# An fp32 two-layer block on one core: a bank wait in the output gemm, the order of row chunks before the up gemm, and an early root table

**Trace summary.** One profiled execution on the slowest core, in us unless ns is written; L12 is line 12 of the kernel. 1 busy time (PEld: TensorE's weight loads), 2 busy tenths in 40 slices (PEclk: granted clock), 3 DMA queues, 4 the chain that ended last, 5 costly groups with the idle time before them and its releaser, 6 DMA issues.

```text
span 3340.3 us, 62930 instructions
## 1 busy us (share of the span) xinstructions
PE 3253.6 (97%) x24420; PEld 3111.4 (93%) x24420; DVE 2095.3 (63%) x2399; ACT 1549.6 (46%) x1933; POOL 432.5 (13%) x420
## 2 busy tenths in 40 slices
PE   6999999999999999999999999999999899999998
PEld 6898889999999999999999999999997889999897
DVE  7788887755555555866775666545554655555555
ACT  4444445554344345346763555544344433434343
POOL 3443443300000000512540000000000000000000
PEclk8999999999999999999999999999999999999999
DMA  6444444555555555454555444555555455555554
GB/s 227 149 157 148 154 145 146 187 183 182 179 180 184 175 182 177 156 190 164 184 189 179 163 151 145 183 176 195 177 184 180 139 189 189 186 190 185 190 186 153
DMA packets 169331, 582.68 MB, mean 174 GB/s; under 512 B 19104, under 2 KB 20896, under 8 KB 168928
## 3 DMA queue, kind: packets, MB, share of 16 engines
q1 hardware_dynamic: 160272, 558.16, 51.0%
q0 software_dynamic: 3696, 12.85, 1.2%
q10 hardware_dynamic: 5216, 9.64, 0.8%
HBM read 573.23 MB, written 7.34 MB: 174 GB/s over the span
## 4 chain that ended last, share of the span: by engine, by line
PE 87%; DVE 8%; ACT 2%; issue 2%; ACTq 0%; DVEq 0%; DMA 0%; SPq 0%
PE gemm_psum L367 22%; PE gemm_psum L368 22%; PE gemm_psum L369 22%; PE gemm_psum L337 4%; PE gemm_psum L339 4%; PE gemm_psum L338 4%; DVE weights_lo L1241 3%; PE gemm_psum L361 1%; PE gemm_psum L362 1%; PE gemm_psum L363 1%; ACT weights_hi L759 1%; PE bank_b L379 1%; DVE projections L1529 0%; PE bank_s L612 0%; PE bank_b L633 0%
## 5 line engine op out<-in xcount | busy, mean ns | idle before, releaser
L1241 DVE TENSOR_TENSOR weights_lo<-weights,weights_hi 128x1024 fp32r<-128x1024 f32 (+2 forms) x1104 | 1341.2, 1228 | 972.1 <-ACT weights_hi L759 966.7
L759 ACT ACTIVATE weights_hi<-weights 128x1024 fp32r<-128x1024 f32 (+2 forms) x1104 | 1109.4, 1018 | 1361.0 <-PE gemm_psum L369 970.3
L367 PE MATMUL gemm_psum<-x_hi,weights_hi 128*128 128x256 f32 x4864 | 1391.8, 286 | 36.1 <-DVE weights_lo L1241 34.2
L368 PE MATMUL gemm_psum<-x_lo,weights_hi 128*128 128x256 f32 x4864 | 1380.6, 284 | 0.0
L369 PE MATMUL gemm_psum<-x_hi,weights_lo 128*128 128x256 f32 x4864 | 1380.1, 284 | 0.0
L367 PEld LDWEIGHTS gemm_psum<-x_hi,weights_hi 128*128 128x128 f32 x4864 | 937.5, 193 | 47.9 <-issue 22.9
L368 PEld LDWEIGHTS gemm_psum<-x_lo,weights_hi 128*128 128x128 f32 x4864 | 937.8, 193 | 1.0
L369 PEld LDWEIGHTS gemm_psum<-x_hi,weights_lo 128*128 128x128 f32 x4864 | 937.7, 193 | 0.0
L367 PE MATMUL gemm_psum<-u_hi,weights_hi 128*128 128x256 f32 x1856 | 535.4, 288 | 17.5 <-DVE weights_lo L1241 15.1
L368 PE MATMUL gemm_psum<-u_lo,weights_hi 128*128 128x256 f32 x1856 | 525.8, 283 | 0.0
L369 PE MATMUL gemm_psum<-u_hi,weights_lo 128*128 128x256 f32 x1856 | 525.6, 283 | 0.0
(11 more groups left out here) (373 smaller groups left out, 2913.9 us busy)
## 6 DMA issues: line engine op xcount, KB each, us to landing
weights<-in_w_branch SPq DMA_DIRECT2D x192, 512.0 KB, 3.3
weights<-in_w_gu SPq DMA_DIRECT2D x176, 512.0 KB, 3.3
weights<-in_w_up SPq DMA_DIRECT2D x128, 512.0 KB, 3.4
weights<-in_w_down SPq DMA_DIRECT2D x128, 512.0 KB, 3.4
weights<-in_w_dn SPq DMA_DIRECT2D x64, 512.0 KB, 3.3
weights<-in_w_in_qk SPq DMA_DIRECT2D x32, 512.0 KB, 3.3
weights<-in_w_mem_k SPq DMA_DIRECT2D x32, 512.0 KB, 3.6
weights<-in_w_mem_v SPq DMA_DIRECT2D x32, 512.0 KB, 3.6
```

Of the source, the lines that this page charges most:

```text
L367: pe.matmul(o, wh, xh[:, kk, :], start=first, stop=False)
L368: pe.matmul(o, wh, xl[:, kk, :], start=False, stop=False)
L759: act.activation(HI[:, j % RING, 0:g.kt * GC], RAW[:, j % RING, 0:g.kt * GC], ACT.Copy)\
L1241: dve.tensor_tensor(LO[:, j % RING, cols], RAW[:, j % RING, cols], HI[:, j % RING, cols].bitcast(f32), ALU.subtract).then_inc(lo_done, 1)
```

**Starting point.**

| what | before |
|---|---|
| time, median of 3 | 3341.37 us (3340.8 to 3343.22) |
| profiled execution, its own time | 3341.99 us |
| span of its records | 3340.3 us |
| TensorE matmul busy | 3253.6 us, 97% |
| VectorE, ScalarE busy | 2095.3 us (63%), 1549.6 us (46%) |
| granted TensorE clock over the run | 0.993 |
| granted clock, 2600 to 2602 us and 2604 to 2606 us | 1.00 and 0.50 |
| last matmul of the output gemm starts | 2590.87 us |

**Reference program.**

```python
def rmsnorm(x, g):
    xf = x.astype(jnp.float32)
    var = jnp.mean(xf * xf, axis=-1, keepdims=True)
    return (xf * lax.rsqrt(var + EPS) * g.astype(jnp.float32)).astype(x.dtype)
...
    x = x + rmsnorm(merged @ w_out, norm_mix_post)
    hm = rmsnorm(x, norm_mlp_pre)
    u = jnp.square(jax.nn.relu(hm @ w_up))
    x = x + rmsnorm(u @ w_down, norm_mlp_post)
```

**Modification.** The output gemm's third and fourth body wait for the squares of the body before the last, not of the last one. The mix makes three chunks before the first `x_lo` and transposes the third into gemm banks 2 and 3, all ahead of piece 0; `z_row` moves from piece 6 to 7 and the first eviction of the up gemm from slot 3 to 4. A small root is put in slot 4 of the last `out2` body. In the last down gemm the squares take row tile 0 first. The last residual sum and the stores go in eight parts.

```diff
+        last_rows = [GP[:, 2 + n, :].rearrange("p (a t) -> p a t", a=2) for n in range(2)]
+        sum_banks = [(bank_a, bank_s), (bank_b, bank_y), last_rows, (bank_a, bank_s)]
...
-            for n in range(4):
+            for n in range(8):
                 sp.wait_ge(x_final, n + 1)
-                half = slice(D // 2 * (n % 2), D // 2 * (n % 2) + D // 2)
-                sp.dma_start(out[:, n // 2, half], h_rows[:, n // 2, half]).then_inc(stored[n], 16)
+                cols = slice(512 * (n % 4), 512 * (n % 4) + 512)
+                sp.dma_start(out[:, n // 4, cols], h_rows[:, n // 4, cols]).then_inc(stored[n], 16)
...
                     if squared:
-                        pe.wait_ge(y_sq, squared + 2 * b() - 2)
+                        pe.wait_ge(y_sq, 2 * b() - 2)
...
-                    rows(out2, b, j, x, squared=0 if b() < 2 else 2)
+                    rows(out2, b, j, x, squared=True)
...
                 pe.wait_ge(z_done, c + 1)
-                if c >= 2:
-                    pe.wait_ge(pre_lo, c - 1)
+                if c == 3:
+                    pe.wait_ge(pre_lo, 1)
...
                                 pe.wait_ge(y_sq, 8)
-                                sum_turned(0)
-                                sum_turned(1)
-                            if j in (1, 2):
-                                sum_turned(j + 1)
+                                pe.wait_ge(evac[1], up.first)
+                                for c in range(3):
+                                    sum_turned(c)
+                            if j == 1:
+                                sum_turned(3)
                             if j < 4:
                                 pe.wait_ge(pre_lo, j + 1)
-                            if j == 6:
+                            if j == 7:
                                 pe.wait_ge(z_diag, 1)
...
+                        if c == 7:
+                            act.activation(row_cols[:, 2:3], consts[:, 0:1], ACT.Sqrt, bias=consts[:, 0:1])
                         act.wait_ge(h_turned, c + 1)
...
-                        for n in (1, 0):
+                        for done, n in enumerate((1, 0) if g is out2 else (0, 1)):
                             src = source(b, n)
-                            wait(act, y_sq, before + 2 * b() + 1 - n)
+                            wait(act, y_sq, before + 2 * b() + done)
...
-                    if slot in (3, 7):
-                        wait(act, up_sq, b(2, first + slot // 4 + 1))
+                    early = first == 0 and isinstance(b(), int) and b() == 0
+                    if slot == (4 if early else 3) or slot == 7:
+                        p = slot // 7
+                        wait(act, up_sq, b(2, first + p + 1))
...
                 row_root(0)
-                for c in range(5):
-                    if c < 4:
-                        for n in range(2):
-                            ins = residual_added(n, slice(512 * c, 512 * c + 512))
-                        ins.then_inc(z_done, 1)
-                    if c > 0:
-                        sum_lower(c - 1)
+                for c in (0, 1, 2):
+                    row_chunk(c)
+                sum_lower(0)
+                row_chunk(3)
+                for c in (1, 2, 3):
+                    sum_lower(c)
...
-            for n in range(4):
-                residual_added(n // 2, slice(D // 2 * (n % 2), D // 2 * (n % 2) + D // 2)).then_inc(x_final, 1)
+            for n in range(8):
+                residual_added(n // 4, slice(512 * (n % 4), 512 * (n % 4) + 512)).then_inc(x_final, 1)
```

More of the change, by code:

```diff
@@ L248, in program @@
         lw_in = [sem("lru_weights_in0"), sem("lru_weights_in1")]
-        stored = [sem(f"stored{n}") for n in range(4)]
+        stored = [sem(f"stored{n}") for n in range(8)]
         vecs_in, tabs_in, b_in, xh_done = sem("vecs_in"), sem("tabs_in"), sem("b_in"), sem("xh_done")
@@ L316, in _, with rows @@
         def _(pe):
-            def rows(g, b, j, operands, squared=0):
+            def rows(g, b, j, operands, squared=False):
                 bank = 2 * (b() % 2)
@@ L691, in _ @@
                         residual_turned(2 * b() + j // 4)
-                    rows(out2, b, j, x, squared=0 if b() < 2 else 2)
+                    rows(out2, b, j, x, squared=True)
             def sum_turned(c):
                 pe.wait_ge(z_done, c + 1)
-                if c >= 2:
-                    pe.wait_ge(pre_lo, c - 1)
+                if c == 3:
+                    pe.wait_ge(pre_lo, 1)
                 for t in range(4):
-                    bank = ((bank_a, bank_s), (bank_b, bank_y))[c % 2][t // 2]
+                    bank = sum_banks[c][t // 2]
                     for n in range(2):
@@ L1215, in f @@
                         sum_squares(slot)
-                    if slot in (3, 7):
-                        wait(act, up_sq, b(2, first + slot // 4 + 1))
-                        act.activation(UH[:, ix(b(4, 2 * (slot // 4)), 2), :], up_space, ACT.Copy).then_inc(up_hi, 1)
+                    early = first == 0 and isinstance(b(), int) and b() == 0
+                    if slot == (4 if early else 3) or slot == 7:
+                        p = slot // 7
+                        wait(act, up_sq, b(2, first + p + 1))
+                        act.activation(UH[:, ix(b(4, 2 * p), 2), :], up_space, ACT.Copy).then_inc(up_hi, 1)
                 return f
@@ L1833, in residual_added, with row_chunk @@
                                                 ALU.mult, ALU.add)
+            def row_chunk(c):
+                for n in range(2):
+                    ins = residual_added(n, slice(512 * c, 512 * c + 512))
+                ins.then_inc(z_done, 1)
             def mixed():
@@ L1866, in f @@
                         sum_root()
[L1867 to L1870, removed]
+                    early = first == 0 and isinstance(b(), int) and b() == 0
+                    if slot == (4 if early else 3) or slot == 7:
+                        p = slot // 7
+                        o = taken(g, b, 3 + 4 * p)
+                        if early and p == 0:
                             dve.wait_ge(z_row, 1)
```

**Outcome.** Run time stayed within half a per cent, down by 0.26%.

| what | before | after |
|---|---|---|
| time, median of 11 runs each, us | 3340.81 (3339.49 to 3343.82) | 3332.63 (3331.35 to 3334.47) |
| ratio after to before | | 0.9974, 95% interval 0.9965 to 0.9982 |
| time of the profiled execution, us | 3341.99 | 3332.64 |
| span of its records, us | 3340.3 | 3330.9 |

What follows compares the result with a forecast made beforehand. TensorE, busy 97% of the span, was taken as the bound, so only its idle stretches could be won. Terms 3.3 + 0.9 + 0.9 + 2.0 + 0.6 + 0.6 = 8.3 us gave 3333.1 us, range 3329.3 to 3337 us.

Steps and rivals of the forecast that it cites:

- The output gemm's wait for squares: Output gemm, third and fourth body: two waits for squares of the body just ended should all go, 3.3 us.
- The table load off the path between the output gemm and the transposes: Mix: the 1.28 us table load leaves the chain; part ran beside VectorE's reduction, so 0.9 us counted.
- The third chunk's transposes and the split of piece 3: Up gemm: transposes move into the first x_lo wait, 0.9 us; earlier split of piece 3 removes the longer wait, 2.0 us.
- The shift of z_row: Up gemm: moving z_row and the next split by a piece keeps the 1.7 us wait; no gain counted.
- The strongest way to a slower kernel: Shifted z_row and first eviction starve TensorE twice as long, clock halves, smaller chunks lengthen the end: about 3343 us; slower 0.02.
- The end: Kernel end: first square starts after one eviction instead of two, 0.6 us; eight stores counted as nothing.
- The clock: Half clock at 2604 to 2606 us may vanish as TensorE idles less, 0.6 us.

**Why the prediction was right, and which of its steps missed.**

It forecast 3333.1 us from 7.7 us of removed waiting and 0.6 us of clock, and 3332.63 us was measured, 8.2 us below the kernel before. The main cause is the removed waiting, nearly all of it TensorE's: with half clock set aside the parts sum to 8.5 us, 3.8 us in the output gemm, 3.0 us in the order of the chunks, 1.0 us in the table load and 0.7 us at the end. Each of these came back in every trace of a kernel that has the part. That the sum of 8.3 us came within 0.1 us of the medians is partly luck: the terms of waiting were booked 0.8 us too small in all, and the 0.6 us of clock, which no run bears out, nearly made up for it. The interval of the ratio allows a gain of 6.0 to 11.7 us; so the sizes come from the traces. Point by point:

- **The output gemm's wait for squares, booked at 3.3 us: 3.8 us.** With this wait alone changed the gemm took 90.74 us instead of 94.54 us, nothing behind it gave that back, and the kernel took 3337.42 us against 3341.5 us for the kernel before beside it. The term was the sum of the listed waits, and each cost 0.25 us more than listed (3.80 less 3.30, over two waits): matmuls here start 0.23 us apart but take 0.39 us, and a wait counts from the end of the last one, so 0.16 us of overlap is lost too; the step behind the first matmul after the wait is 0.31 us. With the wait for the body before the last, TensorE did not wait there at all, so the old one held it for squares of banks that it was not about to write.
- **The table load off the path between the output gemm and the transposes, booked at 0.9 us: 1.0 us.** With the early load taken out of the changed kernel, the distance from the last output matmul to the first transpose went from 4.28 to 5.29 us. The load itself takes 1.28 us, but the row-sum reduction runs beside it. ScalarE had room for it between its splits: no wait of TensorE appeared in the last output body. The Trainium skill, page "ScalarE: Activation LUTs", section "What ACT_TABLE_LOAD costs", gives about 1283 ns for the load, and the trace agrees with 1.28 us. The same section of the Trainium skill adds about 1380 ns of drain for every switch to another set, about 2.66 us in all, which would have made the term about 2.3 us, an estimate by that section of the Trainium skill with the same 0.4 us beside the reduction. The trace disagrees: the small root started at 2580.00 us, right behind the load that ran from 2578.70 us for 1.28 us. With the early load taken out, the load started at 2591.22 us, 0.02 us behind the end of the instruction before it, and the root at 2592.51 us, 0.01 us behind the load. The path lost 1.0 us.
- **The third chunk's transposes and the split of piece 3, booked at 0.9 + 2.0 us: 3.0 us together, with the split at the wrong size.** With the order alone changed, the way from the first matmul of the up gemm to the down gemm was 3.02 us shorter than in the trace of the kernel before that had no half clock there (95.86 against 98.88 us): 0.78 us between pieces 1 and 2, which eight transposes had parted, 1.94 us before piece 3, 0.30 us behind. The third chunk's transposes went into TensorE's wait for the first x_lo, which fell from 1.9 to 0.8 us. The prediction took the longer of two waits for low parts (2.0 us) for that of piece 3 and said that the shorter one would stay. This step was wrong, and it was the other way round: piece 3 waited 1.70 us and that wait went; the 2.05 us of piece 7 stayed, as 2.11 us at piece 8.
- **The shift of z_row, the matmul of the norm, booked at nothing: nothing.** With it put back to piece 6 in the changed kernel, the way from the first up matmul to the down gemm was 97.45 against 97.39 us, and the wait stood before piece 7 again. The strongest way to a slower kernel that was named, TensorE starved longer by this shift, did not occur: one wait of 2.1 us is left of 3.7 us in two. Moving the matmul of the norm and the first eviction by a piece moves the wait by a piece. In the shorter mix its operand was still in time for piece 6.
- **The end, booked at 0.6 us: 0.7 us** (12.43 to 12.47 us before, 11.71 to 11.78 us after). The booked reason was that the first square starts half an eviction sooner. 0.45 us is there when the reduction starts; the rest of that half eviction (0.64 us) is not won, because the reduction now starts behind VectorE's own last pass and not behind the squares. From there on eight smaller residual sums cost VectorE more (5.39 us in all instead of 4.87 us), yet the span ends 0.2 to 0.3 us sooner: from the end of the sums to the end of the span it takes 2.7 us instead of 3.5 us. That the smaller last store is what shortens this was not tried by itself.
- **The clock, booked at 0.6 us as something that TensorE's shorter idle time wins: this step failed.** In the first trace of the kernel before, piece 0 of the up gemm ran mostly at half clock, and the next piece began 5.26 us behind its start; in all other seven traces, old order or new, it was 3.76 to 3.86 us. The kernel before, merely run again, took 3.0 us less from the first up matmul to the down gemm without any change, half of it in piece 0. So the first pair of traces shows 10.8 us behind the start of the output gemm, of which 8.5 us are the change and 2.3 us are clock (0.8 us in the first transposes, 1.5 us in piece 0). The second pair shows 7.7 us: 8.5 us and 0.7 us in the first transposes, less 1.5 us, for there the kernel before has no half clock behind piece 7 and the changed one has it in piece 8.

Two things stay open. Half clock behind the last wait, in piece 7 or 8, costs about 1.5 us. It is missing in three traces (the kernel before run again, with the output gemm's wait alone changed, and with the chunk order alone changed) and there in five (the kernel before the first time, the changed kernel twice, without its early table load, and with z_row back at piece 6). If the change makes it likelier, up to 1.5 us of the 8.5 us are given back on average. And the first matmul of the output gemm came at 2496.33 to 2498.00 us in the three traces with the old order and at 2497.76 to 2499.02 us in the five with the new one, though nothing before it was changed; whether that is more than chance is not shown.

The Trainium skill, page "TensorE: Matmul & The Clock Gate", Part 1, says that the monitor behind the gate is free-running and does not reset when a kernel starts, so that the number of slow matmuls differs between runs. The traces agree that it differs: piece 0 of one and the same kernel took 5.26 us in one execution and 3.77 us in another.

**What to carry to other kernels.**

When TensorE is the bound, add up the waits that its row lists, but check for each one which piece it stands before; two waits of 1.7 and 2.05 us on one line are easily swapped. A wait for "all squares so far" where only an older buffer is reused costs more than is listed for it, here 1.9 us for each 1.65 us. For gains of a few microseconds compare distances between marks in the traces rather than spans, and profile each kernel twice: what differs between two executions of the same program, here up to 3 us in one stretch, must not be booked to the change.

**What the runs showed of the hardware that was not expected.**

- Behind the start of the output gemm everything but the clock repeats: over eight traces the output gemm took 94.52 to 94.56 us or 90.74 us, and the 624.5 us from the first down gemm to the last matmul agreed within 0.01 us.
- Eight transposes from one start can run at full or at half clock: the first matmul of the up gemm came 4.51 or 5.30 us behind the first of them in two builds that are equal up to there.
- The first matmul of the output gemm came at 2496.33 and 2497.51 us in two executions of the kernel before and at 2497.76 and 2499.02 us in two of the kernel after, with the same instructions before it. Most of the difference stands early: the same matmul, at 250.40 us in the first trace, came 1.06 us later when the kernel before was run again, and 1.32 and 1.67 us later in the two traces of the kernel after.
- With nearly equal waits in front (3.3 us in the output gemm, 4.9 us before the transposes, 1.9 and 1.7 us for the first x_lo), the granted clock of piece 0 was 0.50 in one execution and 1.00 in the next, worth 1.5 us (5.26 against 3.77 us).
